# A hybrid decoder step on one core: the last two experts in the order of all others

## The chip, the cores and the metric

The kernel runs on one core of a Trainium2 chip. Time is the device's, in microseconds; smaller is better. The engines are PE (TensorE, matrix products), DVE (VectorE), ACT (ScalarE), POOL (GpSimd) and SP, which here issues transfers. Weights stream from HBM over the core's 16 DMA engines.

## The reference, cut to what matters

One layer of a decoder: sparse attention beside retention, then a mixture of 32 experts, of which each of 320 tokens takes 4, then a final norm. The change touches the mixture alone:

```
def expert_block(args):
    toks, e = args
    gu = x[toks] @ w_gate_up[e] + b_gate_up[e]
    g = jnp.minimum(gu[:, :D_FF], SWIGLU_LIMIT)
    u = jnp.clip(gu[:, D_FF:], -SWIGLU_LIMIT, SWIGLU_LIMIT)
    act = (u + 1.0) * (g * jax.nn.sigmoid(SWIGLU_ALPHA * g))
    return act @ w_down[e] + b_down[e]
out = out.reshape(n_rows, D_MODEL).astype(jnp.float32) * row_w[:, None]
y = jax.ops.segment_sum(out, row_tok, num_segments=n_tok)
```

All is fp32. D_MODEL and D_FF are 1024.

## The kernel before

All 32 experts run, each on up to 64 gathered tokens. An expert's weights are six chunks of 2 MB: four of the gate-up matrix (256 of its 1024 rows each) and two of the down matrix (512 rows each). SP loads them into a ring of six slots; chunk number c of the whole list waits until chunk c - 6 is used up (the semaphore chunk_used, which TensorE raises once per chunk).

Experts go in pairs, 16 of them; a loop covers pairs 1 to 14, and pair 15 (experts 30 and 31) stands behind it. Within an expert (function `expert` of each engine) TensorE does gate_up (L1653: per chunk eight matmuls, sixteen records in the trace), gathers the next expert's rows by a 0/1 matrix (x_rows, L1594), does one combine of the previous pair (L1625, L1629: the two experts' results times their gates back into the rows of all tokens), transposes the activations (L1666), does further combines, and then down (L1680: 32 records). VectorE clamps the gate and up halves (L2315, L2316), ScalarE does the sigmoid (L887, for pair 15 L910), VectorE multiplies (L2320, L2322). ScalarE copies the transposed activations (L896, for pair 15 L916) and the down result (L879, L880).

A pair's combines need the gates' matrix, transposed by TensorE (gate_transpose, L1610) and copied by ScalarE (gather_out, L874). A combine is spread over the next pair; for the last pair all five pieces come at the end, and with them the closing sequence: add to the result (L2269, L2274, L2277 on VectorE), squares (L942 on ScalarE, behind a load of the square root table, L935), the norm, and three stores.

For pair 15 the kernel has a sequence of its own, last_pair: gate_up 30, gate_up 31, down 30, down 31, with loads in that order (the table LAST). The transposition and copy of pair 15's gates stand ahead of down 31 in it. A second pass for experts with over 64 tokens exists in the code (base == NE) and doesn't run in the trace.

```
LAST = [(0, 0), (0, 1), (0, 2), (0, 3), (1, 0), (1, 1), (1, 2), (1, 3), (0, 4), (0, 5), (1, 4), (1, 5)]
```

Of the kernel before, what the change touches and what calls it, by code (L numbers as in the profile page):

```python
# [17 lines left out]
ACT = mybir.ActivationFunctionType  # L18
# [34 lines left out]


PIECES = ((0, 0), (2, 0), (0, 1), (1, 0), (1, 1))
LAST = [(0, 0), (0, 1), (0, 2), (0, 3), (1, 0), (1, 1), (1, 2), (1, 3), (0, 4), (0, 5), (1, 4), (1, 5)]
X1 = KT
NEW = (0, 2, 1, 3)

# [96 lines left out]
def kern(nc, a):  # L156
    with ExitStack() as ctx:
# [24 lines left out]
        def bank(b, n=1):  # L182
            return ps[:, b * BANK:(b + n) * BANK]
# [106 lines left out]
        xT, xg, aTt = z3[:, 0, CGA:CGA + 512], z3[:, 1, CGA:CGA + 512], z3[:, 1, CGA + 512:CGB]  # L290
# [360 lines left out]
        def _(act):  # L651
# [211 lines left out]
            def x_out(n):  # L863

                act.wait_ge(x_mm, n + 1)
                nc.scalar.activation(xg, bank(3), ACT.Copy).then_inc(xg_done, 1)

            def xt_out(n):
                act.wait_ge(xt_tr, n + 1)
                nc.scalar.activation(xT, bank(5), ACT.Copy).then_inc(xt_done, 1)  # L870

            def gather_out(p):
                act.wait_ge(sgt_tr, p + 1)
                nc.scalar.activation(SgT, bank(4)[:, 0:NTOK], ACT.Copy).then_inc(sgt_done, 1)  # L874

            def slots_out(buf, half, used):
                act.wait_ge(chunk_used, used)
                y = ysb[buf][64 * half:64 * half + 64]
                nc.scalar.activation(y[:, 0:512], bank(2)[0:NS], ACT.Copy)  # L879
                nc.scalar.activation(y[:, 512:D], bank(2)[NS:P], ACT.Copy).then_inc(y_done, 1)  # L880
# [21 lines left out]
                expert(p, 0, buf, first, False, sums)  # L902
                expert(p, 1, buf, first, last, sums)

            def last_pair(p, buf):
                n = p * 2
                gather_out(p - 1)
                for half in range(2):
                    act.wait_ge(g_done, n + half + 1)
                    nc.scalar.activation(sgm, gb, ACT.Sigmoid, scale=1.702).then_inc(sig_done, 1)  # L910
                    if half == 0:
                        x_out(n + 1)
                    else:
                        slots_out(buf, 0, n * 6 + 10)
                    act.wait_ge(at_tr, n + half + 1)
                    nc.scalar.activation(aTt, bank(4), ACT.Copy).then_inc(at_done, 1)  # L916
                    if half == 0:
                        xt_out(n + 1)
                gather_out(p)
                slots_out(buf, 1, n * 6 + 12)  # L920

            def experts(count, base):
                x_out(base)
                xt_out(base)
                p0, pairs = base // 2, count // 2
                pair(p0, 0, True, False, base == 0)
                with act.Fori(0, (pairs - 2) // 2) as i:
                    pair(i * 2 + (p0 + 1), 1, False, False)
                    pair(i * 2 + (p0 + 2), 0, False, False)
                if base == 0:  # L930
                    last_pair(pairs - 1, 1)
                else:
                    pair(p0 + pairs - 1, 1, False, True)
                    gather_out(p0 + pairs - 1)
                nc.scalar.activation(st[0:1, 38:39], st[0:1, 38:39], ACT.Sqrt)  # L935
                done = 5 * base // NE
                for i, (t, half) in enumerate(PIECES):
                    act.wait_ge(x1_done, X1 + done + i + 1)
                    n, c = TOK[t], slice(half * BANK, (half + 1) * BANK) if t < 2 else slice(0, D)
                    s = sq_half[:, t, half:half + 1] if t < 2 else st[0:n, 10:11]  # L940
                    at = CGA if t < 2 else 0
                    nc.scalar.activation(z3[0:n, t, at:at + D][:, c], acc[0:n, t, c], ACT.Square,  # L942
                                         accum_out=s).then_inc(ss2_done, 1)
                act.wait_ge(var_done, 3 + base // NE)
                nc.scalar.activation(st[:, 11:14], st[:, 8:11], ACT.Sqrt).then_inc(rstd_done, 1)
# [7 lines left out]
        def _(pe):  # L953
# [764 lines left out]
                expert(p, 0, buf, here, first, False, sums)  # L1718
                expert(p, 1, buf, here + 16, first, last, sums)

            def last_pair(p, buf):
                n = p * 2
                home = [((j + 4) % 6, 16 * ((6 * n + j - 8) // 6 + 2)) for j in range(12)]
                gate_up(n, home[0:4])
                gate_transpose(p - 1)
                x_rows(n + 1)
                combine(p - 1, 1 - buf, 0)
                activation_transposes(n, p, 0)
                x_transpose(n + 1)
                combine(p - 1, 1 - buf, 1)  # L1730
                gate_up(n + 1, home[4:8])
                combine(p - 1, 1 - buf, 2)
                down(n, home[8:10])
                activation_transposes(n + 1, p, 1)
                for i in (3, 4):
                    combine(p - 1, 1 - buf, i)
                gate_transpose(p)
                down(n + 1, home[10:12])

            def experts(count, base):  # L1740
                x_rows(base, base == 0)
                if base == 0:
                    pe.wait_ge(late_here, 48)
                gate_up_bias(base, True)
                x_transpose(base)
                p0, pairs = base // 2, count // 2
                pair(p0, 0, 16 * (base + 1), True, False, base == 0)
                with pe.Fori(0, (pairs - 2) // 2) as i:
                    pair(i * 2 + (p0 + 1), 1, i * 64 + 16 * (base + 3), False, False)
                    pair(i * 2 + (p0 + 2), 0, i * 64 + 16 * (base + 5), False, False)  # L1750
                if base == 0:
                    last_pair(pairs - 1, 1)
                else:
                    pair(p0 + pairs - 1, 1, 16 * (base + count - 1), False, True)
                    gate_transpose(p0 + pairs - 1)
                for i in range(5):
                    combine(p0 + pairs - 1, 1, i)
                    if i == 1:
                        pe.wait_ge(u_done, base + count)
                        for h in range(2):  # L1760
                            last = nc.tensor.matmul(bank(h), const("ones")[96:97], gfin_row[:, h * BANK:(h + 1) * BANK],
                                                    start=True, stop=True)
                        last.then_inc(g2_mm, 1)
# [7 lines left out]
        def _(dve):  # L1771
# [530 lines left out]
                    x = x.rearrange("p (h n) -> p h n", h=2)  # L2302
                nc.vector.tensor_tensor(x, x, tmp, ALU.add)

            def expert(p, i, s, tab, gates, sel, first, last, sums, together=False):
                n = p * 2 + s
                i = i + s
                if not last:
                    pick(n + 1, tab, i + 1, False)
                if s:  # L2310
                    if not first:
                        dve.wait_ge(sgt_tr, p)
                    pick_gates(p, tab, gates, i - 1)
                dve.wait_ge(chunk_used, n * 6 + (2 if s and together else 4))
                nc.vector.tensor_scalar(gb, bank(0), 7.0, None, ALU.min).then_inc(g_done, 1)  # L2315
                nc.vector.tensor_scalar(ub, bank(1), -7.0, 7.0, ALU.max, ALU.min).then_inc(u_done, 1)  # L2316
                if not last:
                    pick_bias(n + 1, sel, i + 1, False)
                dve.wait_ge(sig_done, n + 1)
                nc.vector.tensor_tensor(sgm, sgm, gb, ALU.mult).then_inc(mul_done, 1)  # L2320
                dve.wait_ge(mul_done, n + 1)
                nc.vector.scalar_tensor_tensor(gb, ub, 1.0, sgm, ALU.add, ALU.mult).then_inc(act_done, 1)  # L2322
                if not first:
                    for c in ((2, 3, 4) if s else (0, 1)):
                        add_result(p - 1, c)
                elif sums:
                    for t in ((1, 2) if s else (0,)):
                        start_result(t)

            def pair(p, i, tab, gates, sel, first, last, sums=False, together=False):  # L2330
                expert(p, i, 0, tab, gates, sel, first, False, sums)
                expert(p, i, 1, tab, gates, sel, first, last, sums, together)

            def experts(count, base, tab, gates, sel):
                if base:
# [4 lines left out]
                with dve.Fori(0, (pairs - 2) // 2) as i:  # L2340
                    pair(i * 2 + (p0 + 1), i * 4 + 2, tab, gates, sel, False, False)
                    pair(i * 2 + (p0 + 2), i * 4 + 4, tab, gates, sel, False, False)
                pair(p0 + pairs - 1, count - 2, tab, gates, sel, False, True, together=base == 0)
                for c in range(5):
                    add_result(p0 + pairs - 1, c, True)
                dve.wait_ge(ss2_done, X1 + 5 + 5 * base // NE)
# [129 lines left out]
```

## Time and profile before

| | us |
|---|---|
| median of 3 runs | 1427.84 |
| lowest, highest | 1423.1, 1429.33 |
| the profiled execution | 1424.8 |
| its span, first to last instruction | 1423.0 |

PE is busy 1363.7 us, its weight loads (PEld, beside the products) 556.4, DVE 506.3, ACT 218.5, POOL 63.5. 487 MB are moved. The experts take the stretch from about 472 us to the end. In the timelines below a row is a run of like instructions: start, length, engine, line, operation, what it writes and reads, count, and in brackets the idle time ahead of it and what ended that.

### The profile page before, as it was taken

How to read it: one execution, taken by the hardware profiler on the slowest of the kernel's cores; microseconds unless marked ns; L12 is line 12 of the kernel's file. 1: busy time of each engine (PE TensorE's matmuls, PEld its weight loads, DVE VectorE, ACT ScalarE, POOL GpSimd, SP SyncE). 2: the span in 40 equal slices, each digit the busy share in tenths (PEclk: the TensorE clock that was granted, in tenths of full speed). 3: DMA queues.
4: the chain of work that ended last, by engine and by line, in shares of the span. 5: the costliest groups of instructions: out<-in, count | busy, mean ns of one | idle time of the engine just before them, and what ended most of it. 6: DMA issues, size and time to landing. Idle time of an engine off the chain costs nothing.

```text
span 1423.0 us, 17363 instructions
## 1 busy us (share of the span) xinstructions
PE 1363.7 (96%) x6616; PEld 556.4 (39%) x6616; DVE 506.3 (36%) x1072; ACT 218.5 (15%) x404; POOL 63.5 (4%) x63
## 2 busy tenths in 40 slices
PE   5999999999999999999999999999999999999996
PEld 2554546555456433333333333333333333333332
DVE  5034896863222432233223322232223322233234
ACT  2021232121011311011111010111101111011102
POOL 1002502220001000000000000000000000000000
PEclk9999999999999999999999999999999999999998
DMA  9424254387765979999999999999999999999993
GB/s 390 145 96 161 106 132 156 104 291 277 295 250 220 369 292 413 429 428 428 428 428 428 428 427 431 428 428 428 428 428 430 429 428 429 427 428 427 431 426 146
DMA packets 62268, 487.26 MB, mean 342 GB/s; under 512 B 8295, under 2 KB 30119, under 8 KB 33548
## 3 DMA queue, kind: packets, MB, share of 16 engines
q1 hardware_dynamic: 59916, 481.91, 82.4%
q0 software_dynamic: 1152, 4.19, 0.7%
q8 instruction: 29, 0.48, 0.1%
q10 hardware_dynamic: 1152, 0.52, 0.1%
q14 instruction: 19, 0.16, 0.0%
HBM read 482.49 MB, written 4.08 MB: 342 GB/s over the span
## 4 chain that ended last, share of the span: by engine, by line
PE 36%; DMA 36%; DVE 2%; issue 1%; ACT 0%; SPq 0%; DVEq 0%
DMA ring<-in_w_gate_up 36%; PE ps L1653 17%; PE ps L1680 6%; PE ps L1462 2%; PE ps L1594 2%; PE ps L1625 1%; PE ps L989 1%; PE ps L990 1%; PE ps L1639 1%; PE ps L993 0%; PE ps L1414 0%; PE ps L1302 0%; PE ps L1629 0%; PE ps L1602 0%; PE ps L1578 0%
## 5 line engine op out<-in xcount | busy, mean ns | idle before, releaser
L1653 PE MATMUL ps<-ring,z 128*64 128x512 f32 x2016 | 444.0, 595 | 20.6 <-DMA ring<-in_w_gate_up 19.9
L1653 PEld LDWEIGHTS ps<-ring,z 128*64 128x64 f32 x2016 | 140.1, 137 | 321.6 <-issue 273.3
L2315 DVE TENSOR_SCALAR actT<-ps 128x512 f32<-128x512 f32 x32 | 22.1, 692 | 598.9 <-PE ps L1653 598.9
L1680 PE MATMUL ps<-ring,z 128*64 128x512 f32 x1024 | 226.2, 594 | 0.0
L1680 PEld LDWEIGHTS ps<-ring,z 128*64 128x64 f32 x1024 | 71.9, 137 | 149.1 <-issue 143.7
L1010 PE MATMUL ps<-ring,actT 128*128 128x512 f32 (+1 forms) x208 | 106.5, 594 | 2.3 <-DMA ring<-in_w_in 2.3
L1011 PE MATMUL ps<-ring,actT 128*128 128x512 f32 (+1 forms) x208 | 104.2, 583 | 0.0
L1594 PE MATMUL ps<-z,actT 128*64 128x512 f32 x384 | 89.1, 596 | 1.2 <-DVE actT L2248 1.2
L1625 PE MATMUL ps<-z,aT 128*128 128x512 f32 x128 | 66.2, 619 | 1.3 <-ACT z L880 1.3
L2277 DVE TENSOR_TENSOR xr<-xr,z 128x512 f32<-128x512 f32 (+1 forms) x80 | 63.8, 797 | 2.7
L2269 DVE TENSOR_TENSOR z<-ps,z 128x512 f32<-128x512 f32 x64 | 44.1, 690 | 51.1 <-PE ps L1625 51.0
L1011 PEld LDWEIGHTS ps<-ring,actT 128*128 128x128 f32 x208 | 39.8, 191 | 47.9 <-issue 46.5
L879 ACT ACTIVATE z<-ps 64x512 f32<-64x512 f32 x32 | 18.9, 590 | 245.1 <-PE ps L1680 245.1
L887 ACT ACTIVATE actT<-actT 128x512 f32<-128x512 f32 x30 | 18.8, 627 | 242.8 <-DVE actT L2315 242.8
L1010 PEld LDWEIGHTS ps<-ring,actT 128*128 128x128 f32 x208 | 38.0, 191 | 44.6 <-issue 40.4
L1024 PE MATMUL ps<-ring,actT 128*64 128x256 f32 (+1 forms) x208 | 46.4, 376 | 0.0
L1023 PE MATMUL ps<-ring,actT 128*64 128x256 f32 (+1 forms) x208 | 46.4, 376 | 0.0
L1916 DVE MAX8 st<-ring 64x8 f32<-64x1032 f32 (+2 forms) x48 | 45.0, 937 | 1.3
L1594 PEld LDWEIGHTS ps<-z,actT 128*64 128x64 f32 x384 | 26.6, 137 | 47.2 <-issue 45.8
L1917 DVE MATCH_REPLACE8 ring<-st,ring 64x1032 f32<-64x1032 f32 (+2 forms) x48 | 44.2, 920 | 0.0
L874 ACT ACTIVATE aT<-ps 128x320 f32<-128x320 f32 x16 | 7.0, 438 | 226.5 <-PE ps L1610 226.5
L1462 PE MATMUL ps<-actT,ring 128*128 128x320 f32 x128 | 35.8, 436 | 0.0
(353 smaller groups left out, 1161.9 us busy)
## 6 DMA issues: line engine op xcount, KB each, us to landing
ring<-in_w_gate_up SPq DMA_DIRECT2D x126, 2048.0 KB, 22.7
ring<-in_w_down SPq DMA_DIRECT2D x64, 2048.0 KB, 20.6
ring<-in_w_in SPq DMA_DIRECT2D x12, 2048.0 KB, 29.4
ring<-in_w_ada SPq DMA_DIRECT2D x11, 2048.0 KB, 15.6
ring<-in_w_out SPq DMA_DIRECT2D x2, 2048.0 KB
z<-in_cache_kT SPq DMA_DIRECT2D x40, 64.0 KB, 1.8
z<-in_w_ada SPq DMA_DIRECT2D x1, 2048.0 KB, 19.3
z<-in_cache_ikT SPq DMA_DIRECT2D x64, 32.0 KB, 2.1
```

What stands on the lines that cost most here:

```text
L1010: nc.tensor.matmul(bank(0)[:, 0:w], hT[:, k, 0:P], wz[i][:, k, 0:w], **se)
L1011: last = nc.tensor.matmul(bank(1)[:, 0:w], hT[:, k, P:2 * P], wz[i][:, k, 0:w], **se)
L1023: nc.tensor.matmul(bank(2)[0:NS, 0:h], hT[:, k, 2 * P:NTOK], wz[i][:, k, 0:h], **se)
L1024: last = nc.tensor.matmul(bank(2)[NS:P, 0:h], hT[:, k, 2 * P:NTOK], wz[i][:, k, h:w], **se)
L1462: last = nc.tensor.matmul(bank(6 + c % 2)[:, 0:NTOK], w[:, k, c % 4 * P:(c % 4 + 1) * P], hT[:, k, :], start=k == 0, stop=k == KT - 1)
L1594: last = nc.tensor.matmul(bank(3)[64 * i:64 * i + 64, :], S[:, t, :], h2[:, t, i * BANK:(i + 1) * BANK], start=t == 0, stop=t == 2)
L1625: nc.tensor.matmul(bank(b), SgT[:, t * P:(t + 1) * P], ysb[buf][:, half * BANK:(half + 1) * BANK], start=True, stop=True).then_inc(cmb_mm, 1)
L1653: done = nc.tensor.matmul(bank(q // 2)[64 * (q % 2):64 * (q % 2) + 64, :], lhs, homes[home][4 * (k % 2) + q], start=False, stop=k == 7)
L1680: done = nc.tensor.matmul(bank(2)[64 * q:64 * q + 64, :], lhs, homes[home][2 * (k % 4) + q], start=k == 0, stop=k == 7)
L1916: step(nc.vector.max(m8, v))
L1917: step(nc.vector.match_replace(v, m8, v, TAKEN))
L2277: last = nc.vector.tensor_tensor(acc[0:n, t, c], acc[0:n, t, c], tmp3[0:n, t, c], ALU.add)
```

## The change

Pair 15 takes the functions that all other pairs take (pair, with last=True, which only leaves out work for a next expert). The functions last_pair of PE and ACT, the table's special order, and a VectorE wait that belongs to them go.

```diff
-LAST = [(0, 0), (0, 1), (0, 2), (0, 3), (1, 0), (1, 1), (1, 2), (1, 3), (0, 4), (0, 5), (1, 4), (1, 5)]
+LAST = [(s, k) for s in range(2) for k in range(6)]
...
# ScalarE
-            def last_pair(p, buf):
-                n = p * 2
-                gather_out(p - 1)
-                for half in range(2):
-                    act.wait_ge(g_done, n + half + 1)
-                    nc.scalar.activation(sgm, gb, ACT.Sigmoid, scale=1.702).then_inc(sig_done, 1)
-                    if half == 0:
-                        x_out(n + 1)
-                    else:
-                        slots_out(buf, 0, n * 6 + 10)
-                    act.wait_ge(at_tr, n + half + 1)
-                    nc.scalar.activation(aTt, bank(4), ACT.Copy).then_inc(at_done, 1)
-                    if half == 0:
-                        xt_out(n + 1)
-                gather_out(p)
-                slots_out(buf, 1, n * 6 + 12)
...
-                if base == 0:
-                    last_pair(pairs - 1, 1)
-                else:
-                    pair(p0 + pairs - 1, 1, False, True)
-                    gather_out(p0 + pairs - 1)
+                pair(p0 + pairs - 1, 1, False, True)
+                gather_out(p0 + pairs - 1)
...
# TensorE
-            def last_pair(p, buf):
-                n = p * 2
-                home = [((j + 4) % 6, 16 * ((6 * n + j - 8) // 6 + 2)) for j in range(12)]
-                gate_up(n, home[0:4])
-                gate_transpose(p - 1)
-                x_rows(n + 1)
-                combine(p - 1, 1 - buf, 0)
-                activation_transposes(n, p, 0)
-                x_transpose(n + 1)
-                combine(p - 1, 1 - buf, 1)
-                gate_up(n + 1, home[4:8])
-                combine(p - 1, 1 - buf, 2)
-                down(n, home[8:10])
-                activation_transposes(n + 1, p, 1)
-                for i in (3, 4):
-                    combine(p - 1, 1 - buf, i)
-                gate_transpose(p)
-                down(n + 1, home[10:12])
...
-                if base == 0:
-                    last_pair(pairs - 1, 1)
-                else:
-                    pair(p0 + pairs - 1, 1, 16 * (base + count - 1), False, True)
-                    gate_transpose(p0 + pairs - 1)
+                pair(p0 + pairs - 1, 1, 16 * (base + count - 1), False, True)
+                gate_transpose(p0 + pairs - 1)
...
# VectorE
-                dve.wait_ge(chunk_used, n * 6 + (2 if s and together else 4))
+                dve.wait_ge(chunk_used, n * 6 + 4)
```

What stands in a row on the engines at this place follows. A row is a line, an operation, what it writes and reads, the shape and the count. The lines of the changed file are lower: L1619 is the bias of gate_up (before L1639), L1633 gate_up (L1653), L1605 and L1609 combine (L1625, L1629), L1646 the activation transposes (L1666), L1660 down (L1680), L1590 gate_transpose (L1610).

TensorE, from the sample piece of pair 14's combine in expert 30 to the second piece of pair 15's combine, before:

```order
L1629 MATMUL ps<-z,aT 64x512 x2
L1639 MATMUL ps<-actT 64x512 x4
L1653 MATMUL ps<-ring,z 64x512 x32
L1625 MATMUL ps<-z,aT 128x512
L1680 MATMUL ps<-ring,z 64x512 x16
L1666 MATMUL ps<-cst,actT 128x128 x4
L1625 MATMUL ps<-z,aT 128x512 x2
L1610 MATMUL ps<-cst,aT 128x128 x2
L1610 MATMUL ps<-cst,aT 128x64
L1680 MATMUL ps<-ring,z 64x512 x16
L1625 MATMUL ps<-z,aT 128x512
L1629 MATMUL ps<-z,aT 64x512 x2
```

TensorE, the same stretch, with the change:

```order
L1609 MATMUL ps<-z,aT 64x512 x2
L1660 MATMUL ps<-ring,z 64x512 x16
L1619 MATMUL ps<-actT 64x512 x4
L1633 MATMUL ps<-ring,z 64x512 x32
L1605 MATMUL ps<-z,aT 128x512
L1646 MATMUL ps<-cst,actT 128x128 x4
L1605 MATMUL ps<-z,aT 128x512 x2
L1660 MATMUL ps<-ring,z 64x512 x16
L1590 MATMUL ps<-cst,aT 128x128 x2
L1590 MATMUL ps<-cst,aT 128x64
L1605 MATMUL ps<-z,aT 128x512
L1609 MATMUL ps<-z,aT 64x512 x2
```

Down 30 has moved ahead of gate-up 31, and the gates' transposes from ahead of down 31 to behind it.

ScalarE, from the sigmoid of expert 31 to the table load, before (L910 sigmoid, L879 and L880 result copy, L916 copy of the transposed activations, L874 copy of the gates):

```order
L910 ACTIVATE actT<-actT 128x512
L879 ACTIVATE z<-ps 64x512
L880 ACTIVATE z<-ps 64x512
L916 ACTIVATE z<-ps 128x512
L874 ACTIVATE aT<-ps 128x320
L879 ACTIVATE z<-ps 64x512
L880 ACTIVATE z<-ps 64x512
L935 ACT_TABLE_LOAD
```

ScalarE, from the result copy of expert 30, with the change (L887 sigmoid, L896 copy of the transposed activations):

```order
L879 ACTIVATE z<-ps 64x512
L880 ACTIVATE z<-ps 64x512
L887 ACTIVATE actT<-actT 128x512
L896 ACTIVATE z<-ps 128x512
L879 ACTIVATE z<-ps 64x512
L880 ACTIVATE z<-ps 64x512
L874 ACTIVATE aT<-ps 128x320
L915 ACT_TABLE_LOAD
```

Expert 30's result copy has moved ahead of expert 31's sigmoid, and the copy of the gates from ahead of the last result copy to behind it.

## Rows read from the trace of the kernel before

**Rows 1.** The page: busy times, DMA share in 40 slices

```profile
PE 1363.7 (96%) x6616; PEld 556.4 (39%) x6616; DVE 506.3 (36%) x1072; ACT 218.5 (15%) x404; POOL 63.5 (4%) x63
DMA  9424254387765979999999999999999999999993
```

**Rows 2.** Chain of work in order of time: start, length, what; experts 29 and 30

```profile
1300.89 3.68 PE ps L1653 x16
...
1330.26 3.68 PE ps L1653 x16
1333.95 25.62 DMA ring<-in_w_gate_up
1359.61 3.65 PE ps L1653 x16
```

**Rows 3.** Busy time, one expert: length, PE, PEld, DVE, ACT, POOL, clock, DMA share, GB/s

```profile
1333.74:1363.20 29.46, 28.54 (x133) 9.56 (x129) 7.33 (x14) 3.50 (x6) 0.00 (x0) 1.00 1.00 427
```

**Rows 4.** Timeline, TensorE, expert 29 from its last gate-up quarter

```profile
1330.26 3.65 PE L1653 MATMUL ps<-ring,z 128*64 128x512 f32 x16 [1.07 <-DMA ring<-in_w_gate_up]
...
1338.33 1.88 PE L1625 MATMUL ps<-z,aT 128*128 128x512 f32 x4
1340.14 7.09 PE L1680 MATMUL ps<-ring,z 128*64 128x512 f32 x32
```

**Rows 5.** Timeline, VectorE and TensorE's weight loads, the same expert

```profile
1333.96 0.69 DVE L2315 TENSOR_SCALAR actT<-ps 128x512 f32<-128x512 f32 x1 [18.59 <-PE ps L1653]
...
1336.08 0.69 DVE L2322 SCALAR_TENSOR_TENSOR actT<-actT 128x512 f32<-128x512 f32 x1
...
1336.95 0.20 PEld L1666 LDWEIGHTS ps<-cst,actT 128*128 128x128 f32 x1 [0.24 <-DVE actT L2322]
```

**Rows 6.** Timeline, TensorE, from gate-up 31 to the first closing combine

```profile
1370.53 13.95 PE L1653 MATMUL ps<-ring,z 128*64 128x512 f32 x64
...
1385.47 7.17 PE L1680 MATMUL ps<-ring,z 128*64 128x512 f32 x32
1392.57 0.75 PE L1666 MATMUL ps<-cst,actT 128*128 128x128 f32 x4
1393.15 1.88 PE L1625 MATMUL ps<-z,aT 128*128 128x512 f32 x4
1394.87 0.58 PE L1610 MATMUL ps<-cst,aT 128*128 128x128 f32 x3
1395.39 7.09 PE L1680 MATMUL ps<-ring,z 128*64 128x512 f32 x32
1403.77 1.12 PE L1625 MATMUL ps<-z,aT 128*128 128x512 f32 x2 [1.29 <-ACT z L880]
```

**Rows 7.** Timeline, ScalarE, from the copy of pair 15's gates

```profile
1395.49 0.44 ACT L874 ACTIVATE aT<-ps 128x320 f32<-128x320 f32 x1 [0.99 <-PE ps L1610]
1402.52 0.59 ACT L879 ACTIVATE z<-ps 64x512 f32<-64x512 f32 x1 [6.59 <-PE ps L1680]
...
1403.73 1.28 ACT L935 ACT_TABLE_LOAD   x1
...
1406.38 0.63 ACT L942 ACTIVATE z<-xr 128x512 f32<-128x512 f32 x1 [1.15 <-DVE xr L2277]
```

**Rows 8.** Timeline, weight loads, down 31; then one us by stretch, columns as in Rows 3

```profile
1398.73 0.29 PEld L1680 LDWEIGHTS ps<-ring,z 128*64 128x64 f32 x4 [0.57 <-DMA ring<-in_w_down]
...
1397.00:1398.00 1.00, 1.00 (x6) 0.29 (x4) 0.00 (x0) 0.00 (x0) 0.00 (x0) 1.00 0.12 49
```

**Rows 9.** Timeline, TensorE, early; then by stretch, there and in the tail

```profile
23.97 3.50 PE L976 MATMUL ps<-z,cT 128*32 128x512 f32 x16 [1.99 <-DMA z<-in_w_ada]
...
28.86 1.92 PE L976 MATMUL ps<-ring,cT 128*32 128x512 f32 x16 [0.33 <-DMA ring<-in_w_ada]
...
25.00:25.50 0.50, 0.50 (x4) 0.00 (x0) 0.00 (x0) 0.00 (x0) 0.00 (x0) 0.50 1.15 492
...
1404.00:1406.00 2.00, 2.00 (x7) 0.43 (x7) 1.04 (x2) 1.22 (x2) 0.00 (x0) 1.00 0.00 0
```

More of the change, by code:

```diff
@@ L2303, in start_result, with expert @@
                 nc.vector.tensor_tensor(x, x, tmp, ALU.add)
-            def expert(p, i, s, tab, gates, sel, first, last, sums, together=False):
+            def expert(p, i, s, tab, gates, sel, first, last, sums):
                 n = p * 2 + s
@@ L2328, in expert, with pair @@
                         start_result(t)
-            def pair(p, i, tab, gates, sel, first, last, sums=False, together=False):
+            def pair(p, i, tab, gates, sel, first, last, sums=False):
                 expert(p, i, 0, tab, gates, sel, first, False, sums)
-                expert(p, i, 1, tab, gates, sel, first, last, sums, together)
+                expert(p, i, 1, tab, gates, sel, first, last, sums)
             def experts(count, base, tab, gates, sel):
@@ L2342, in experts @@
                     pair(i * 2 + (p0 + 2), i * 4 + 4, tab, gates, sel, False, False)
-                pair(p0 + pairs - 1, count - 2, tab, gates, sel, False, True, together=base == 0)
+                pair(p0 + pairs - 1, count - 2, tab, gates, sel, False, True)
                 for c in range(5):
```

## The prediction

> **What bounds the kernel now.** First the page's busy shares, its row of DMA shares and its chain of work [rows 1]: TensorE is busy 96% of the span and the DMA engines are at 9 tenths or more in every slice of the second half but the last, so both are nearly full and neither share says which one sets the pace. The chain of work in order of time does [rows 2]: in the expert loop it alternates between 25.6 us of a gate-up transfer and 3.65 to 3.68 us of the sixteen matmul records that were waiting for it, and its beat (start of one such group to the next) is 1330.26 - 1300.89 = 29.37 and 1359.61 - 1330.26 = 29.35 us. In the same loop the DMA engines move 427 GB/s at a share of 1.00, while TensorE is busy for 28.54 of 29.46 us [rows 3]. So the weights' transfers set the pace, and TensorE is about 1 us per expert from setting it. The change lies wholly behind the group at 1359.61, the last quarter of expert 30's gate-up. Behind it both programs transfer the same eight chunks of 2 MB: the question is how much work is left when the last of them land.
>
> **What the sequence of before buys.** It loads and computes gate-up 31 ahead of down 30. The activation work of expert 31 (clamps, sigmoid, two products) then runs under the matmuls of down 30: in the tail TensorE goes from gate-up 31 at 1370.53 through down 30 to the start of down 31 at 1395.39 with its rows end to end [rows 6]. Down 31's second half was weighed against the very last transfer: its weight load stood 0.57 us at 1398.73, released by that transfer [rows 8]. So the last chunk lands just before 1398.73, and the kernel before is bound by transfers up to there, within about half a microsecond. What follows is half a down product and the closing work.
>
> **The change, part by part.**
>
> 1. Transfers. SP issues the same twelve chunks, in the order of all other experts. The order of bytes changes, their number doesn't, and the ring of six slots is as full as in the loop. The last chunk is issued when six of the pair's chunks are used up: before that was half way through gate-up 31, 1370.53 + 7.0 = 1377.5 [rows 6]; with the change it is the end of down 30, which starts 9.88 us behind its quarter as in expert 29 [rows 4] and takes 7.1: 1359.61 + 9.88 + 7.1 = 1376.6. Both are over 20 us ahead of the landing, so the queue never runs dry and I take the last landing as unchanged, just before 1398.73. The fourth gate-up chunk of expert 31 becomes the sixth of the eight rather than the fourth, so it arrives one whole beat after expert 30's: 1359.61 + 29.36 = **1388.97** is when TensorE can start the last quarter of gate-up 31. Before had that product finished at about 1384.5. The two down chunks land behind it, a sixth of a beat (4.9 us) apart, which meets 1398.73.
>
> 2. Activation and transposes of expert 31. Odd experts in the loop show this stretch without any change [rows 4, 5]: last quarter started at 1330.26; the first clamp starts at 1333.96, the last product (L2322) starts at 1336.08, runs 0.69, and the first weight load of the transposes, released by it, stands at 1336.95, that is 6.69 us after the quarter. In the loop TensorE fills this time with the gather of the next expert's rows (L1594) and a combine (L1625). Expert 31 has no next expert: only the combine of 1.1 us is left, so about 2 us of TensorE idle are laid open here. Transposes start at 1388.97 + 6.69 = 1395.66.
>
> 3. Transposes and two combines before down 31. They take 0.58 us (1392.57 to 1393.15) [rows 6] and 1.81 us (1338.33 to 1340.14) [rows 4]. ScalarE's copy of the transposed activations (512 columns, as the result copies with their 0.59 us [rows 7]) is hidden under the combines; without that cover it would add 0.6. Down 31 starts at 1395.66 + 0.58 + 1.81 = **1398.05**, against 1395.39: **+2.66 us**. From its start to the first row of the result copy (L879) are 7.13 us [rows 6, 7], here 1398.05 + 7.13 = 1405.18. Its second chunk is wanted at about 1401.5 and lands before 1398.7, so DMA waits no more at the end: 2.8 us of slack.
>
> 4. Copy of the gates. Before, the transposes of pair 15's gates and ScalarE's copy of them (L874, 0.44 us at 1395.49) ran under down 31. Now the transposes stand behind down 31 on TensorE, and the copy behind both result copies on ScalarE. The transposes (0.5 us) are covered by the two result copies of 1.25 us; the copy is not: 0.44 and some 0.03 of hand-over, **+0.47 us** [rows 7], before the first closing combine may start. That one moves from 1403.77 to 1405.18 + 1.25 + 0.47 = 1406.90.
>
> 5. Table load. ScalarE's load of the square root table (1.28 us [rows 7]) starts behind that copy, at 1406.9, and ends at 1408.2. The first square waits for VectorE anyhow, until 1406.38 + 3.13 = 1409.5. It costs nothing, with over a microsecond of cover.
>
> 6. What is removed: VectorE waits in expert 31 for its own gate-up's count rather than for an earlier number; same event. Bounds on the whole from the nearest rows: not below 0, since the last transfer and the half product behind it stay; a gain has no row, as before has no idle TensorE to remove between 1370.53 and 1402.5. Not above 3.1 + 0.6 + 0.6 + 1.3 = 5.6 us, if the activation copy, the gates' transposes (0.58 [rows 6]) and the table load all came out of their covers.
>
> **Sum.** 2.66 + 0.47 = **+3.1 us**. The profiled execution took 1424.8 us at a span of 1423.0; with the change 1427.9 and 1426.1. It lies 3.0 under the median of the runs, 1427.84; the four executions known (1423.1, 1424.8, 1427.84, 1429.33) have a mean of 1426.3, and I put the forecast there: 1426.3 + 3.1 = **1429.4 us**.
>
> **Rivals.**
>
> *The clock falls for a while.* The new pause lasts from 1388.97 + 3.65 + 1.1 = 1393.7 to 1395.66, 2 us, with another of about 1 us ahead of the last quarter. Behind a wait of 1.99 us that ended at 23.97 the granted clock was 0.50, the level of 1.2 GHz, and sixteen records took 3.50 us where as many took 1.92 at 28.86 [rows 9]: +1.6. For: the pause is as long. Against: the pause of 1.29 us ahead of 1403.77 [rows 6] kept the clock at 1.00, 2.4 GHz [rows 9], and the loop's pauses of 1 us do so 30 times; here dense products stand before and between the pauses. It would give 3.1 + 1.6 = +4.7, 1431.0. The Trainium skill's page "TensorE: Matmul & The Clock Gate", section "Part 1: The HAM clock gate", says that the slow level is the default and that activity releases it; the early rows agree. By that rule this rival is the one to watch, and +4.7 would be the sum.
>
> *The clock falls and stays down through down 31.* The same place, the other side: 7.1 us of down product at half the clock would take 14.2, and +3.1 + 7.1 = +10.2 us, 1436.5, slower by more than 0.5%. It decides when over 4.0 us are added, which takes all but a microsecond or so of the product at the lower level. Against it: the records at 28.86 ran at full pace again, 5 us behind the slow ones' start, after hardly more than 3.5 us of matmuls.
>
> *Nothing is lost.* If the activation chain is shorter when TensorE is idle, or gate-up 31's last chunk arrives up to 2.66 us ahead of its beat, then down 31 starts at 1395.4 and the last chunk sets the end as before: 0 to +0.5 us, 1426.5. For: the DMA share tails off from 1.00 to 0.12 before the last landing [rows 8], so the engines are not even, and a chunk's last part is a single engine's matter. Against: the beat has held within 0.02 us. The Trainium skill's page "DMA: Bandwidth & Descriptors", section "Why a DMA increments its semaphore by 16 and not by 1", says that the engines finish independently and a transfer counts only when all have; the tail-off agrees. By that, a changed order can't bring a landing forward as long as the slowest engine is always loaded.
>
> **How the numbers follow.** Forecast 0.66; clock for a while 0.14; nothing lost 0.10; clock down throughout 0.04; 0.06 for runs whose scatter (1423.1 to 1429.3) hides any of it. A measurement here can tell about 0.5%, 7.1 us, from no change. Only the long clock case and a third of the scatter lie above, and another third below: faster 0.02, same 0.92, slower 0.06. Range: 0 to +4.7 about the mean of 1426.3 gives 1426.3 to 1431.0; with 1.8 below and 3.5 above for where a median of a few runs falls, 1424.5 to 1434.5.
>
> **What would show it.** In the changed trace: gate-up 31's last sixteen records start 29.3 to 29.4 us behind those of expert 30, after a DMA wait of about 1 us; behind them a TensorE gap of about 2 us released by VectorE's last activation product; down 31 starts some 38.4 us after expert 30's last quarter (before: 35.8) and waits for no transfer; ScalarE's row of 128x320 stands between result copy and table load, and releases the first closing combine; from there to the end of the span the same 19.2 us. Wrong would be: a granted clock under 1.00 in down 31 (a clock rival), a DMA wait inside it (the transfers were not level), or a last quarter well ahead of its beat (nothing lost).

## The result, and the profile with the change

| | before | with the change |
|---|---|---|
| median of 20 runs, us | 1425.64 | 1428.16 |
| profiled execution's span, us | 1423.0 | 1425.3 |
| ratio to before (95% interval) | | 1.0022 (1.0014 to 1.0030) |

With the change the kernel is 0.22% slower, 3.1 us. The ratio leaves out one run of each kernel that took some 4980 us; it gives a little more than the two medians, which differ by 2.5 us. The forecast was +3.1 us and 1429.4.

The two profiled executions differ already ahead of the change (expert 0 begins at 472.05 before and at 470.42 with the change), so everything below is counted from one mark, the start of expert 30's last gate-up quarter, where the two programs begin to differ: 1359.61 before [rows 2], 1357.39 with the change. TensorE's rows of the changed kernel from the mark's product on (start, length, engine, line, operation, tiles, count, idle time ahead and its cause; L1633 is gate-up, L1605 combine, L1646 the activation transposes, L1660 down, L1590 the gates' transposes):

```profile
1357.39 3.65 PE L1633 MATMUL ps<-ring,z 128*64 128x512 f32 x16 [0.94 <-DMA ring<-in_w_gate_up]
...
1367.19 7.04 PE L1660 MATMUL ps<-ring,z 128*64 128x512 f32 x32
...
1375.18 10.52 PE L1633 MATMUL ps<-ring,z 128*64 128x512 f32 x48
1386.77 3.65 PE L1633 MATMUL ps<-ring,z 128*64 128x512 f32 x16 [1.07 <-DMA ring<-in_w_gate_up]
1390.36 1.12 PE L1605 MATMUL ps<-z,aT 128*128 128x512 f32 x2
1393.33 0.75 PE L1646 MATMUL ps<-cst,actT 128*128 128x128 f32 x4 [1.85 <-DVE actT L2280]
1393.92 3.33 PE L1605 MATMUL ps<-z,aT 128*128 128x512 f32 x4
1397.18 7.29 PE L1660 MATMUL ps<-ring,z 128*64 128x512 f32 x32
1404.39 0.64 PE L1590 MATMUL ps<-cst,aT 128*128 128x128 f32 x3
1406.27 1.10 PE L1605 MATMUL ps<-z,aT 128*128 128x512 f32 x2 [1.23 <-ACT z L880]
```

Set against [rows 6]: the row of 32 records of down 30 now stands ahead of gate-up 31. The last quarter of gate-up 31 starts one beat behind the mark (29.38 us), after a wait of 1.07 us for its transfer; before had no wait in that product. Then comes a second thing that before didn't have, a pause of 1.85 us that VectorE's last activation product ends. The two combines behind the transposes take 3.33 us for four records, where before they took 1.88. The stretches of the granted clock show the reason (columns as in [rows 3], clock third from the end):

```profile
1393.00:1394.00 1.00, 0.67 (x5) 0.67 (x6) 0.96 (x3) 0.00 (x0) 0.00 (x0) 1.00 0.96 410
1394.00:1395.00 1.00, 1.00 (x3) 0.45 (x3) 0.60 (x1) 0.60 (x1) 0.00 (x0) 0.61 0.54 229
1395.00:1396.00 1.00, 1.00 (x2) 0.33 (x1) 0.42 (x1) 0.00 (x0) 0.00 (x0) 0.50 0.19 82
1396.00:1397.00 1.00, 1.00 (x2) 0.00 (x0) 0.96 (x2) 0.00 (x0) 0.00 (x0) 0.50 0.00 0
1397.00:1398.00 1.00, 1.00 (x5) 0.43 (x6) 0.69 (x1) 0.00 (x0) 0.00 (x0) 0.69 0.00 0
1398.00:1399.00 1.00, 1.00 (x8) 0.28 (x5) 0.69 (x1) 0.00 (x0) 0.00 (x0) 1.00 0.00 0
```

Behind the pause the clock goes to 0.50, the level of 1.2 GHz, for some 3.4 us, and back to 2.4 GHz in down 31. It falls at about 1394.2, some 0.9 us after TensorE is at work again. The chain of work in order of time names the path (start, length, what); there was a row of down 30 where now the activation chain of VectorE and ScalarE stands:

```profile
1386.77 3.68 PE ps L1633 x16
1390.47 0.70 DVE actT L2273
1391.20 0.64 ACT actT L887
1391.86 0.70 DVE actT L2278
1392.59 0.70 DVE actT L2280
...
1393.33 0.75 PE ps L1646 x4
1394.08 3.17 PE ps L1605 x4
1397.25 7.24 PE ps L1660 x32
1404.51 0.59 ACT z L879
1405.11 0.60 ACT z L880
```

ScalarE's closing rows, against [rows 7]: the copy of the gates (128x320) has moved between the result copies and the table load.

```profile
1404.51 0.59 ACT L879 ACTIVATE z<-ps 64x512 f32<-64x512 f32 x1 [9.80 <-PE ps L1660]
1405.11 0.59 ACT L880 ACTIVATE z<-ps 64x512 f32<-64x512 f32 x1
1405.73 0.44 ACT L874 ACTIVATE aT<-ps 128x320 f32<-128x320 f32 x1
1406.18 1.28 ACT L915 ACT_TABLE_LOAD   x1
...
1408.85 0.63 ACT L922 ACTIVATE z<-xr 128x512 f32<-128x512 f32 x1 [1.17 <-DVE xr L2235]
```

In microseconds behind the mark:

| | before | with the change | forecast |
|---|---|---|---|
| last quarter of gate-up 31 | | 29.38 | 29.36 |
| transposes start | | 35.94 | 36.05 |
| down 31 starts | 35.78 | 39.79 | 38.44 |
| first closing combine | 44.16 | 48.88 | 47.29 |
| end of the span | 63.4 | 67.9 | 66.5 |

From here on the tail is the stretch from the mark to the end of the span. It is 4.5 us longer: 3.1 were forecast, and the slow records account for the rest (the four combine records take 1.45 us more and down 31 0.20 us more; small terms of the other sign make up the difference). That the whole kernel is only 3.1 us slower leaves about 1.4 us on the other side, ahead of the mark; the last experiment's section comes back to it.

### The profile page after: what moved, and what is told of

It reads as the page before. It is cut to its first block, busy times and chain, and to the rows that moved or that the text cites. A ratio compares the mean times of both kernels' runs of the same rounds, so it can differ in the third digit from the quotient of the medians.

```text
span 1425.3 us, 17363 instructions
## 1 busy us (share of the span) xinstructions
PE 1367.4 (96%) x6616; PEld 558.8 (39%) x6616; DVE 506.2 (36%) x1072; ACT 218.4 (15%) x404; POOL 63.4 (4%) x63
## 4 chain that ended last, share of the span: by engine, by line
DMA 38%; PE 35%; DVE 2%; issue 1%; ACT 0%; SPq 0%; DVEq 0%
DMA ring<-in_w_gate_up 38%; PE ps L1633 16%; PE ps L1660 5%; PE ps L1442 2%; PE ps L1574 2%; PE ps L1605 1%; PE ps L969 1%; PE ps L970 1%; PE ps L1619 1%; PE ps L973 0%; PE ps L1394 0%; PE ps L1282 0%; PE ps L1558 0%; PE ps L1582 0%; PE ps L1646 0%
## 5 line engine op out<-in xcount | busy, mean ns | idle before, releaser
L1633 PE MATMUL ps<-ring,z 128*64 128x512 f32 x2016 | 444.3, 595 | 21.0 <-DMA ring<-in_w_gate_up 20.4
L1633 PEld LDWEIGHTS ps<-ring,z 128*64 128x64 f32 x2016 | 140.2, 137 | 322.1 <-issue 272.9
L1660 PE MATMUL ps<-ring,z 128*64 128x512 f32 x1024 | 226.2, 595 | 0.0
L1660 PEld LDWEIGHTS ps<-ring,z 128*64 128x64 f32 x1024 | 72.2, 137 | 150.2 <-issue 146.0
L1605 PE MATMUL ps<-z,aT 128*128 128x512 f32 x128 | 67.6, 632 | 1.2 <-ACT z L880 1.2
L2235 DVE TENSOR_TENSOR xr<-xr,z 128x512 f32<-128x512 f32 (+1 forms) x80 | 63.8, 797 | 2.7
L887 ACT ACTIVATE actT<-actT 128x512 f32<-128x512 f32 x32 | 20.0, 626 | 257.9 <-DVE actT L2273 257.9
L991 PEld LDWEIGHTS ps<-ring,actT 128*128 128x128 f32 x208 | 39.6, 190 | 47.2 <-issue 45.9
L879 ACT ACTIVATE z<-ps 64x512 f32<-64x512 f32 x32 | 18.9, 589 | 248.8 <-PE ps L1660 248.8
L1574 PEld LDWEIGHTS ps<-z,actT 128*64 128x64 f32 x384 | 26.6, 137 | 47.2 <-issue 45.8
L874 ACT ACTIVATE aT<-ps 128x320 f32<-128x320 f32 x16 | 7.0, 437 | 225.6 <-PE ps L1590 225.5
```

What stands on the lines that cost most here:

```text
L991: last = nc.tensor.matmul(bank(1)[:, 0:w], hT[:, k, P:2 * P], wz[i][:, k, 0:w], **se)
L1574: last = nc.tensor.matmul(bank(3)[64 * i:64 * i + 64, :], S[:, t, :], h2[:, t, i * BANK:(i + 1) * BANK], start=t == 0, stop=t == 2)
L1605: nc.tensor.matmul(bank(b), SgT[:, t * P:(t + 1) * P], ysb[buf][:, half * BANK:(half + 1) * BANK], start=True, stop=True).then_inc(cmb_mm, 1)
L1633: done = nc.tensor.matmul(bank(q // 2)[64 * (q % 2):64 * (q % 2) + 64, :], lhs, homes[home][4 * (k % 2) + q], start=False, stop=k == 7)
L1660: done = nc.tensor.matmul(bank(2)[64 * q:64 * q + 64, :], lhs, homes[home][2 * (k % 4) + q], start=k == 0, stop=k == 7)
L2235: last = nc.vector.tensor_tensor(acc[0:n, t, c], acc[0:n, t, c], tmp3[0:n, t, c], ALU.add)
```

## Experiments

The early gates and the change itself were profiled several times, all others once. The rows below before's that have no ratio are of single executions. The numbers are counted from the same mark: start of down 31, first closing combine, end of the span.

| kernel | down 31 | closing combine | end | ratio to before (95%) |
|---|---|---|---|---|
| before | 35.78 | 44.16 | 63.4 | |
| with the change | 39.79 | 48.88 | 67.9 | 1.0022 (1.0014 to 1.0030) |
| change, again | 39.49 | 48.91 | 67.9 | 1.0027 (1.0016 to 1.0038) |
| change, third | 40.02 | 48.91 | 67.9 | |
| change, fourth | 39.75 | 49.04 | 68.2 | |
| pause filled | 38.33 | 47.22 | 67.4 | 1.0020 (1.0009 to 1.0032) |
| gates early | 38.74 | 47.12 | 67.0 | 1.0024 (1.0012 to 1.0036) |
| gates early, again | 38.75 | 47.13 | 67.3 | |
| gates early, third | 38.74 | 47.12 | 67.1 | |
| both | 38.75 | 47.13 | 67.2 | 1.0010 (1.0001 to 1.0020) |
| before, gates late | 35.33 | 44.57 | 63.6 | 1.0002 (0.9992 to 1.0013) |
| change, two more clamps | 41.09 | 49.98 | 69.0 | 1.0035 (1.0021 to 1.0049) |
| before, two more clamps | 35.76 | 44.14 | 63.3 | 0.9992 (0.9980 to 1.0005) |
| before, half of down 30 held back | 35.85 | 44.23 | 63.3 | 0.9993 (0.9981 to 1.0004) |

### Is the activation chain exposed, and was it covered before?

Two more clamps of expert 31's gates on VectorE, into the sigmoid's buffer, once in each kernel:

```diff
+                if last:
+                    for _ in range(2):
+                        step(nc.vector.tensor_scalar(sgm, bank(0), 7.0, None, ALU.min))
                 nc.vector.tensor_scalar(gb, bank(0), 7.0, None, ALU.min).then_inc(g_done, 1)
```

In the change:

> The change with two more clamps (0.69 us each) on VectorE ahead of expert 31's own. Theory of the exposed chain: they lie on the path, down 31 starts 1.3 to 1.5 us later behind expert 31's last gate-up quarter (10.4 us in the change's trace, 9.0 if the clock doesn't fall), and so does the end: tail from expert 30's last quarter about 69.3, or 68.0 to 69.3 by what the clock does. Rival, the chain is hidden and the transfers or TensorE's clock set the start of down 31: unchanged tail of 67.9.

In the kernel before:

> The kernel before with the same two clamps. Theory: down 30 (7.1 us) covers the chain of about 3 us, so 1.4 us more stay hidden: tail 63.4, ratio 1.000. Rival, the chain is on the path there too: 64.8.

The change with the clamps, TensorE's timeline, in which the pause has grown from 1.85 to 3.30 us:

```profile
1387.49 3.65 PE L1633 MATMUL ps<-ring,z 128*64 128x512 f32 x16 [1.04 <-DMA ring<-in_w_gate_up]
1391.08 1.12 PE L1605 MATMUL ps<-z,aT 128*128 128x512 f32 x2
1395.50 1.13 PE L1646 MATMUL ps<-cst,actT 128*128 128x128 f32 x4 [3.30 <-DVE actT L2283]
1396.42 2.88 PE L1605 MATMUL ps<-z,aT 128*128 128x512 f32 x4
1399.23 7.09 PE L1660 MATMUL ps<-ring,z 128*64 128x512 f32 x32
```

The transposes start 8.01 us behind the last quarter instead of 6.56, which is the 1.45 us of the two clamps, and the closing combine starts 1.1 us later. The slow stretch of the clock now begins in the pause, at about 1395.0, so some 0.3 us less of it falls on work. The kernel before with the same clamps keeps 44.14 against 44.16. Its timeline shows the cover: the clamps and the chain run from 1387.35 to 1391.6, down 30's product from 1388.29 to 1395.45.

```profile
1387.35 1.42 DVE L2317 TENSOR_SCALAR actT<-ps 128x512 f32<-128x512 f32 x2 [10.93 <-PE ps L1653]
1388.29 7.16 PE L1680 MATMUL ps<-ring,z 128*64 128x512 f32 x32
...
1390.91 0.69 DVE L2325 SCALAR_TENSOR_TENSOR actT<-actT 128x512 f32<-128x512 f32 x1
...
1395.38 0.75 PE L1666 MATMUL ps<-cst,actT 128*128 128x128 f32 x4
```

So 1.45 us on this chain cost 1.1 us in one kernel and nothing in the other: the exposure is shown. It isn't the whole loss, though. Between the mark and down 31 TensorE has no idle time in before; with the gates in the same order and no fall of the clock there (the kernel "gates early" below) it has 1.06 us ahead of the last quarter of gate-up 31, for its transfer, and 1.85 us behind it, for the chain. Together these are 2.91 of the 2.96 us by which down 31 starts later.

### How much cover is needed, or is it the order of the transfers?

The kernel before, with only the second chunk of down 30 behind gate-up 31, in loads and products (not shown: down also gets the argument ks, and VectorE's wait counts one chunk more):

```diff
-LAST = [(0, 0), (0, 1), (0, 2), (0, 3), (1, 0), (1, 1), (1, 2), (1, 3), (0, 4), (0, 5), (1, 4), (1, 5)]
+LAST = [(0, 0), (0, 1), (0, 2), (0, 3), (0, 4), (1, 0), (1, 1), (1, 2), (1, 3), (0, 5), (1, 4), (1, 5)]
...
                 combine(p - 1, 1 - buf, 1)
-                gate_up(n + 1, home[4:8])
+                down(n, [home[4], home[9]], ks=range(4))
+                gate_up(n + 1, home[5:9])
                 combine(p - 1, 1 - buf, 2)
-                down(n, home[8:10])
+                down(n, [home[4], home[9]], ks=range(4, 8))
```

> The kernel before with only one down chunk of expert 30 held back behind gate-up 31, in loads and in products: gate-up 30, first half of down 30, gate-up 31, second half of down 30, down 31. Theory: half a down product (3.5 us) with the combine (1.1) is cover enough for the activation chain of 3 us, and the last chunk lands as before: no pause over 0.3 us, tail 63.4 to 63.7, ratio 1.000. Rival, it is the order of the transfers that costs (gate-up 31 later by one chunk, 4.9 us of the 9.8): about half of the loss, tail 65 to 66.

```profile
1387.67 1.13 PE L1625 MATMUL ps<-z,aT 128*128 128x512 f32 x2
1388.88 3.65 PE L1680 MATMUL ps<-ring,z 128*64 128x512 f32 x16
1392.47 0.75 PE L1666 MATMUL ps<-cst,actT 128*128 128x128 f32 x4
1393.05 1.88 PE L1625 MATMUL ps<-z,aT 128*128 128x512 f32 x4
```

This is TensorE's timeline of that kernel: between the combine, the half product of 3.65 us and the transposes there is no pause, and down 31 starts at 35.85. The whole loss is gone though half of the reordering of the transfers is there. So half of the reordering costs nothing while something runs beside the chain. What the full order costs by itself was not run: gate-up 31 has no wait for a transfer here, and the wait of 1.07 us comes only with its last chunk sixth of the eight.

### The clock

The change again, to see whether the slow stretch belongs to it:

> The changed kernel once more, to see whether the fall of the clock belongs to it or to one execution. From the start of expert 30's last gate-up quarter to the end of the span before took 1423.0 - 1359.61 = 63.4 us, the change 1425.3 - 1357.39 = 67.9. Theory: exposed activation chain, 3.1 us in every execution, and up to 1.5 us more in those where the clock falls behind the pause: 66.5 to 68.0 us here, ratio to before 1.002 to 1.003. Rival: all of the 4.5 us is there in every execution, so 67.9 again, ratio 1.003.

It came again, at the same place: four combine records in 2.99 us, down 31 in 7.62. The closing combine starts at 48.91. The rival written there, that all of the 4.5 us is in every execution, is what came here and in two more. Then the pause was filled:

```diff
+                if last and n < NE:
+                    for t in range(2):
+                        for i in range(2):
+                            nc.tensor.matmul(bank(3)[64 * i:64 * i + 64, :], S[:, t, :], h2[:, t, i * BANK:(i + 1) * BANK],
+                                             start=t == 0, stop=t == 1)
                 activation_transposes(n, p, s, first)
```

> The change with eight more matmul records (1.7 us, gathers without a reader, into a free bank) in the TensorE pause in front of the activation transposes of expert 31. Theory of the clock: the pause of 1.85 us all but closes, the granted clock stays at 1.00, the two combines in front of down 31 take 1.8 rather than 3.3 us, and the tail from expert 30's last quarter is 66.4 to 66.6 us rather than 67.9. Rival, the fall has nothing to do with this pause: clock at 0.50 and 3.3 us as before, tail 67.9 or more. A rival that idle TensorE is itself what costs: the time goes back to before, tail 63.4, ratio 1.000.

TensorE's timeline of it (L1689 is the filling), and the clock of a stretch behind it:

```profile
1393.81 1.13 PE L1605 MATMUL ps<-z,aT 128*128 128x512 f32 x2
1394.87 1.94 PE L1689 MATMUL ps<-z,actT 128*64 128x512 f32 x8
1396.79 0.75 PE L1646 MATMUL ps<-cst,actT 128*128 128x128 f32 x4
1397.37 1.88 PE L1605 MATMUL ps<-z,aT 128*128 128x512 f32 x4
1399.18 7.09 PE L1660 MATMUL ps<-ring,z 128*64 128x512 f32 x32
...
1412.02 4.54 PE L1605 MATMUL ps<-z,aT 128*128 128x512 f32 x6
```

```profile
1396.00:1399.00 3.00, 3.00 (x12) 1.16 (x8) 2.56 (x5) 0.60 (x1) 0.00 (x0) 1.00 0.68 289
1413.00:1415.00 2.00, 2.00 (x4) 0.78 (x3) 1.23 (x3) 1.15 (x2) 0.00 (x0) 0.50 0.00 0
```

The first half came as expected: no pause, clock 1.00, combines 1.88 us, and the closing combine at 47.22, where the forecast had 47.29. The second didn't: the tail is 67.4, not 66.4 to 66.6. The clock fell after all, 15 us further on, in the closing combines: the last six records take 4.54 us, where before they took 3.06, and the closing part is 20.1 us long instead of 19.0 to 19.2. The timed ratio, 1.0020, isn't to be told from the change's. That the filling kept the clock up at this place is likely but not shown: the kernel with early gates, below, keeps it there without filling.

### The gates

In the change, gates ahead of down 31 again:

```diff
+                if last:
+                    gate_transpose(p)
                 down(n, chunks[4:6], first and not s)
...
                 if not last:
                     xt_out(n + 1)
+                else:
+                    gather_out(p)
                 slots_out(buf, half, n * 6 + 6)
```

> The change with one part undone: pair 15's gates are transposed ahead of down 31 and copied ahead of the result copy, as in before. Theory: the closing combine starts 1.25 us behind the first result copy instead of 1.76, 0.5 us less; the transposes (0.5 us) move into the path ahead of down 31, which gives it back on TensorE: net -0.5 + 0.5, 0 within 0.2 us, so a tail of 67.9 (66.4 if the clock doesn't fall). Rival, the step of the sum as predicted, 0.47 us come back: tail 67.4.

And in the kernel before, gates behind down 31, the one part of the change alone:

```diff
-                gate_transpose(p)
                 down(n + 1, home[10:12])
+                gate_transpose(p)
...
-                gather_out(p)
                 slots_out(buf, 1, n * 6 + 12)
+                gather_out(p)
```

> The kernel before with one part of the change alone: pair 15's gates transposed behind down 31 and copied behind the result copy. Theory: down 31 starts 0.5 us earlier but its second half waits for the last chunk, which lands as before, so it ends at most 0.1 us earlier; the copy then adds 0.5 us: tail 63.8 rather than 63.4, ratio 1.000. Rival, TensorE and not the last chunk sets the end of down 31: the two cancel, tail 63.4.

In the kernel before, the late gates cost 44.57 - 44.16 = 0.4 us at the closing combine. Down 31 starts 0.45 us earlier, but its second half waits for the last chunk, which a weight load of that kernel shows:

```profile
1399.06 0.20 PEld L1680 LDWEIGHTS ps<-ring,z 128*64 128x64 f32 x4 [1.01 <-DMA ring<-in_w_down]
```

At the end of the span only 0.2 us of the 0.4 are left (63.6 against 63.4, between the 63.8 and 63.4 of the two expectations), since the closing part is 19.0 us long with late gates and 19.2 with early ones. The weight load stands 39.12 us behind its mark (1359.94), as 1398.73 is behind 1359.61 [rows 8]: with TensorE early by half a microsecond the chunk comes when it came. So the kernel before is bound by the last transfer up to this load. In the change, where nothing waits for that chunk, the position of the gates is worth 47.22 - 47.12 = 0.1 us (the filled kernel against the one with early gates, both at full clock there). So the net of 0 within 0.2 us came, and not the 0.47 us of the rival: the copy leaves the path behind down 31 and the transposes, 0.5 us, enter the one ahead of it. The tail of 67.0 us was neither of the two expected, because of the clock.

The kernel with early gates held a surprise: it has the pause of 1.85 us, but not the slow stretch behind it (the last row is the stretch of the granted clock, columns as in [rows 3]).

```profile
1393.44 1.13 PE L1606 MATMUL ps<-z,aT 128*128 128x512 f32 x2
1396.42 0.75 PE L1647 MATMUL ps<-cst,actT 128*128 128x128 f32 x4 [1.85 <-DVE actT L2282]
1397.01 1.88 PE L1606 MATMUL ps<-z,aT 128*128 128x512 f32 x4
...
1396.00:1399.00 3.00, 2.58 (x10) 1.44 (x10) 2.56 (x5) 0.60 (x1) 0.00 (x0) 1.00 0.63 268
```

Its clock also fell in the closing combines, as with the filling (4.54 us for the last six records). Both repairs together:

> The change with both repairs, matmuls in the pause and the gates ahead of down 31. Theory: what is left is the exposed chain, which neither touches: tail 66.4 to 66.6 (the same as with the filling alone), still 3 us over before. Rival: the pieces come apart differently and the tail is under 65.5.

The closing combine starts at 47.13 and the tail is 67.2, again with a fall in the closing part (closing part 20.1 us). The exposed chain is left, as expected; the range given for the tail was missed by 0.6 us, with the filling alone by 0.8. The timed ratio, 1.0010, is less than a tail 3.8 us over before would give. The profiled execution was the slowest of the ten, 1430.94 against a median of 1426.8, and its mark, at 1361.89, is the second latest of all; what the other nine did ahead of the mark isn't known.

### Does chance decide where the clock falls?

> A third execution of the change to read its clock. So far the pause of 1.85 us was followed by a stretch at 0.50 in both profiles of the change and in none of the one with early gates, which has the same pause. Theory that the phase of the clock's control against the program decides: either can come up; with a fall the closing combine starts 48.9 us behind expert 30's last quarter, without one 47.2 to 47.3. Rival, the early gates' transposes are what keeps the clock: 48.9 each time for the change.

> A fourth execution of the change, as the third: 48.9 us with a fall of the clock, 47.2 to 47.3 without one.

> The change with early gates, once more. Theory that the phase decides: the clock may fall here too, and the closing combine then starts 48.7 us behind expert 30's last quarter rather than 47.1. Rival, the gates' order keeps the clock: 47.1 again, 1.00 in the stretch.

> The change with early gates a third time. So far the clock fell behind the pause in four of four executions of the change and in none of two of this kernel, whose TensorE rows are the same up to the place of the fall. Theory that chance (phase) decides: a fall here, closing combine 48.7 us behind expert 30's last quarter. Rival, something fixed in the program decides: 47.1 us again, and the fall comes in the closing part.

The change fell behind the pause both times (48.91 and 49.04), the kernel with early gates neither time (47.13 and 47.12, with six closing records in 4.54 us). So the clock fell there in four of four executions of the change, and in none of three with the gates ahead of down 31, though TensorE's rows up to the fall and the pause of 1.85 us are alike in both. It also fell with the clamps, where the pause is 3.30 us. Chance is a poor explanation of four and three; the gates' order can't be the direct one, since it comes later than the fall. What could differ is the time from the program's start: the four and the one with the clamps began expert 30's last quarter at 1357.39, 1357.11, 1359.93, 1356.80 and 1358.14, the early-gates ones at 1360.50, 1359.25 and 1361.45. The ranges overlap, and the cause stays open.

The part ahead of the experts moves too, by more than what is looked for. Expert 0's first gather began at 470.42, 470.14, 472.56 and 469.86 in the four executions of the change, and at 472.05 in before and 472.38, 474.18 and 472.27 in the three kernels built on it. On average that is 2.0 us less with the change, whose code is the same there, but one kernel alone scatters by 2.7 us. With the pause filled it was 473.77, with early gates 473.56, 471.86 and 474.32, with both 474.76.

Most of it arises in the first 52 us. The first product of 128x256 begins at 50.31 in before and at 48.37, 48.37, 52.17 and 48.09 in the change; from there to expert 0 it is 420.4 to 422.1 us in all executions but the one with both repairs (425.3). In that early stretch the granted clock falls behind waits for transfers, and not at the same rows in each execution: the sixteen records that before has at 23.97 in 3.50 us [rows 9] took 2.73, 2.54, 3.59 and 2.62 in the change, and the sixteen that before has at 28.86 in 1.92 us took 3.34, 3.44, 1.92 and 3.39. The first execution of the change:

```profile
24.49 2.73 PE L956 MATMUL ps<-z,cT 128*32 128x512 f32 x16 [1.99 <-DMA z<-in_w_ada]
...
29.38 3.34 PE L956 MATMUL ps<-ring,cT 128*32 128x512 f32 x16 [0.35 <-DMA ring<-in_w_ada]
```

That can be where the missing 1.4 us of the total are, but it isn't shown for the timed runs, and why the fall takes one row or another was not tested. With intervals of 3 us, the timed ratios couldn't have shown the 0.5 to 0.9 us by which the tails with the pause filled or the gates early are shorter.

## Why the prediction came out

**The bound and the mark** held. The beat of 29.36 us brought the last quarter of gate-up 31 at 29.38, and the last chunk is released at 39.12 us behind the mark in before and in the same kernel with late gates. In the change nothing waits for it.

**The exposed chain** (+2.66 at the start of down 31) held in size, where the clock didn't fall: 38.33 with the pause filled against the forecast's 38.44. The transposes came 6.56 us behind the quarter instead of 6.69: the clamp chain of expert 29, from which the figure was read, has a copy of 0.18 us for the next expert's bias in it, which expert 31 doesn't have. The pause was 1.85 us where I had 2. The name says too little: 2.9 us of waits were laid open, 1.07 for the last gate-up chunk and 1.85 for the chain, while the gates' transposes (0.5 us) left the path. The term of 2.66 holds all three without saying so.

**The gates' copy** (+0.47) held: the span from the first result copy to the closing combine grew from 1.25 to 1406.27 - 1404.51 = 1.76 us. Taken with the transposes that left the path ahead of down 31, moving the gates cost 0.1 us net. The transposes and the table load stayed under their covers: the first square starts 2.58 us behind the closing combine, before 2.61.

**The rivals' chances** were wrong in one case. "The clock falls for a while" had 0.14 and came in all four executions of the change. Its price, +1.6 us, was right: 48.9 against 47.2 to 47.3 at the closing combine. The step that failed is the argument against it: I held that dense products before the pause and the loop's pauses of 1 us without a fall speak for a clock that stays. With this pause of 1.85 us, 4.7 us behind one of 1.07, it didn't. The argument wasn't empty, since the kernel with early gates kept its clock behind the same pause; what decides isn't known. The fall that came back within 3.5 us of work [rows 9] did so here too, so the long rival (+10.2) didn't arise. The Trainium skill's page "TensorE: Matmul & The Clock Gate", section "Part 1: The HAM clock gate", says that the slow level is the default and that activity releases it. The traces agree in kind: the lower level came behind a pause, and the clock was back at 1.00 with TensorE at work. That the same pause left it at 1.00 in three executions of another kernel doesn't follow from this.

**The sum** was right in the total partly by luck. In the tail, 3.1 us were forecast and 4.5 came, since the clock's term was left out; in the total, +3.1 us is what the ratio gives. The profiled executions of the change made up for it ahead of the mark, in a part that the change doesn't touch; whether the timed runs did so too isn't shown. Of the 1.2 us by which the time of 1429.4 was too high, 0.7 are its base, 1426.3 against a median of 1425.64. A reader who sees only the total would take the working as confirmed to a tenth, and it isn't.

**Nothing lost** didn't come: gate-up 31's last chunk kept its beat in all kernels with the change: 29.35 to 29.54 us behind the mark.

No kernel here beats the one before: half of down 30 held back is level with it (0.9993, interval 0.9981 to 1.0004).

## What to carry to other kernels

A special order at the end of a pipeline is worth the waits that it covers, here 1.85 us of chain and 1.07 us for a transfer: compare the length of the last item's chain between two products (2.9 us here) with what else is left to run beside it. A combine alone (1.1 us) was too little; with half a down product (3.6 us) it was as good as with a whole one. Count from a mark inside the trace when the difference is a few microseconds: the part ahead of it moved by 2.7 us between executions of one kernel, nearly as much as the change was worth. A newly opened pause of TensorE should be priced with the clock that may fall behind it, and with the pause filled the clock may fall elsewhere, as it did here.

## What the runs showed of the hardware

A TensorE pause of 1.85 us, with one of 1.07 us some 5 us ahead of it and dense products between, was followed by about 3.4 us at 0.50 of the clock in four of four executions of the change, and in none of three of a kernel that is the same up to there. The fall came 0.5 to 1.2 us after TensorE was at work again. With the pause at 3.30 us, in one execution, it came inside the pause.

In the five executions built on the change where it didn't fall there, with or without the pause, it fell some 15 us later in the closing combines: the closing part took 19.9 to 20.1 us instead of 19.0 to 19.2. In the five where it did, those combines ran at full clock. So the clock cost about 1.6 us at one place or about 1 at the other. Behind the mark of the four executions of before and the kernels based on it, it fell only when TensorE had nothing left to do. What makes this difference is open.
